# Split-float trunk kernel: VectorE runs four small operations before the next unit's first low part, and one output product moves ahead of four transposes

## The diff under test

In units that lead, VectorE's low part of the next unit's b11 slab is moved behind `seven_add(a, 1)`, `seven_gate(a, 1)`, `seven_act_lo(a, 0)` and `seven_gate(a, 2)`. In the mix of layer 0, the second column block of the second half of the first output slab is issued on TensorE ahead of `y_transposes(1)` instead of behind it. No operation is added or taken away.

```diff
@@ VectorE, seven(a)
                     seven_add(a, 0)
                     next_lo()
                     seven_gate(a, 0)
-                    if leads:
-                        next_lo()
                     seven_add(a, 1)
                     seven_gate(a, 1)
                     seven_act_lo(a, 0)
                     seven_gate(a, 2)
                     if leads:
+                        next_lo()
                         block_add(a + 2, 0)
                         seven_act_lo(a, 1)
                         seven_add(a, 2)
@@ TensorE, mix(l), l == 0
                     scores(l, 2)
                     out_slab(l, 0, 0)
                     out_slab(l, 0, 1, (0,))
+                    out_slab(l, 0, 1, (1,))
                     y_transposes(1)
-                    out_slab(l, 0, 1, (1,))
                     out_slab(l, 1, 0, (0,))
                     attend(l, 2, lambda: out_slab(l, 1, 0, (1,)))
```

## What the kernel has to compute

```python
for layer in range(DEPTH):                       # 2
    xn = rms_norm(h, norm_mix_g[layer])
    ...
        mix = jnp.concatenate([y_a, y_b], axis=-1) @ ab_w_out[j]     # layer 0
    ...
    h = h + mix
    hn = rms_norm(h, norm_ffn_g[layer])
    h = h + (jax.nn.silu(hn @ ffn_w_gate[layer]) * (hn @ ffn_w_up[layer])) @ ffn_w_down[layer]
return rms_norm(h, norm_final_g)
```

## The kernel as it stood

| | |
|---|---|
| median of 3 runs | 554.42 us (554.32 to 554.76) |
| profiled execution, span | 553.8 us |
| TensorE (PE) busy | 547.2 us, 99% |
| VectorE (DVE) busy | 472.1 us, 85% |
| ScalarE (ACT) busy | 349.4 us, 63% |
| granted TensorE clock | nine tenths or more of full speed in all 40 slices |
| low parts (VectorE L1124, 128 x 2048) | mean 2211 ns, 71 of them in the costliest group |
| all waits of the matmuls that the profile lists | 1.4 us |

### Its profile

How to read it: one execution, slowest core, us unless ns; L and a number is a source line. 1 busy time by engine, 2 the same in 40 slices (tenths; PEclk the granted TensorE clock), 3 DMA queues, 4 the chain that set the end, 5 groups by cost and what they waited for, 6 DMA issues and landing times.

```text
span 553.8 us, 7400 instructions
## 1 busy us (share of the span) xinstructions
PE 547.2 (99%) x2790; PEld 461.5 (83%) x2790; DVE 472.1 (85%) x608; ACT 349.4 (63%) x474; POOL 28.0 (5%) x69
## 2 busy tenths in 40 slices
PE   9999999999999999999999999999999999999996
PEld 8899978888888787888888888888888888888885
DVE  5769996899988989978697998977989898998775
ACT  6878774664767577655575376636666676848624
POOL 1200001101010010000000000001010101000000
PEclk9999999999999999999999999999999999999999
DMA  8996445854979979694469522409779797998102
GB/s 291 408 410 210 186 151 200 276 133 117 285 291 231 367 142 377 164 344 153 151 232 362 194 87 76 146 8 317 290 173 335 225 295 268 239 362 219 48 1 76
DMA packets 33012, 122.42 MB, mean 221 GB/s; under 512 B 3793, under 2 KB 4945, under 8 KB 30929
## 3 DMA queue, kind: packets, MB, share of 16 engines
q1 hardware_dynamic: 30528, 105.04, 50.3%
q0 software_dynamic: 2304, 16.78, 15.9%
q10 hardware_dynamic: 144, 0.14, 0.1%
HBM read 120.89 MB, written 1.05 MB: 220 GB/s over the span
## 4 chain that ended last, share of the span: by engine, by line
PE 80%; DVE 14%; DMA 4%; ACT 1%; issue 1%; DVEq 0%; POOLq 0%; ACTq 0%
PE bank L1783 14%; PE bank L1785 14%; PE bank L1784 14%; DVE w_lo L1124 7%; PE bank L2244 6%; PE bank L2245 6%; PE bank L2249 6%; PE bank L1894 4%; PE bank L2216 3%; PE bank L1897 2%; DMA spare<-in_slabs 2%; DMA raw<-in_slabs 2%; PE bank L1844 1%; PE bank L2221 1%; PE bank L1847 1%; PE bank L1840 1%
## 5 line engine op out<-in xcount | busy, mean ns | idle before, releaser
L1124 DVE TENSOR_TENSOR w_lo<-raw,w_hi 128x2048 fp32r<-128x2048 f32 (+2 forms) x71 | 156.3, 2211 | 21.3 <-ACT w_hi L680 19.7
L680 ACT ACTIVATE w_hi<-raw 128x2048 fp32r<-128x2048 f32 (+2 forms) x66 | 120.6, 1842 | 5.1 <-DMA raw<-in_slabs 2.9
L1783 PE MATMUL bank<-w_lo,yT_hi 128*128 128x512 f32 (+1 forms) x226 | 90.8, 402 | 0.0
L1785 PE MATMUL bank<-w_hi,yT_lo 128*128 128x512 f32 (+1 forms) x226 | 87.9, 389 | 0.0
L1784 PE MATMUL bank<-w_hi,yT_hi 128*128 128x512 f32 (+1 forms) x226 | 87.8, 388 | 0.0
L1124 DVE TENSOR_TENSOR w_lo<-sixth_raw,w_hi 128x2048 fp32r<-128x2048 f32 x22 | 50.3, 2285 | 5.5 <-ACT w_hi L680 5.5
L2244 PE MATMUL bank<-w_hi,forms_hi 128*128 128x512 f32 x128 | 50.4, 394 | 0.0
L1783 PEld LDWEIGHTS bank<-w_lo,yT_hi 128*128 128x128 f32 x226 | 42.5, 188 | 9.3 <-DVE yT_lo L1681 1.2
L1785 PEld LDWEIGHTS bank<-w_hi,yT_lo 128*128 128x128 f32 x226 | 42.4, 188 | 9.0
L2245 PE MATMUL bank<-w_hi,forms_lo 128*128 128x512 f32 x128 | 49.9, 390 | 0.0
L1784 PEld LDWEIGHTS bank<-w_hi,yT_hi 128*128 128x128 f32 x226 | 42.6, 188 | 7.6
(11 more groups left out here) (276 smaller groups left out, 1136.2 us busy)
## 6 DMA issues: line engine op xcount, KB each, us to landing
raw<-in_slabs SPq DMA_DIRECT2D x146, 512.0 KB, 8.6
sixth_raw<-in_slabs SPq DMA_DIRECT2D x28, 512.0 KB, 12.6
sixth_raw<-in_slabs POOLq DMA_DIRECT2D x6, 1024.0 KB, 11.1
spare<-in_slabs SPq DMA_DIRECT2D x12, 512.0 KB, 5.0
raw<-in_slabs POOLq DMA_DIRECT2D x6, 1024.0 KB, 9.5
spare<-in_slabs POOLq DMA_DIRECT2D x4, 1024.0 KB, 12.6
raw<-in_slabs SPq DMA_DIRECT2D x5, 256.0 KB, 4.8
h<-in_x SPq DMA_DIRECT2D x2, 512.0 KB, 6.7
```

The source lines that it names most:

```text
L680: A(w_of(s, c), raw_of(r, c), ACT.Copy).then_inc(hi_ready, 1)
L1124: V.tensor_tensor(w_of(s, c, 1), raw_of(preps[s][0], c), w_of(s, c).bitcast(F32), ALU.subtract).then_inc(lo_ready, 1)
L1783: T.matmul(o, st_hi, mv_lo, start=first, stop=False, skip_group_check=onto)
L1785: return T.matmul(o, st_lo, mv_hi, start=False, stop=last, skip_group_check=onto)
```

## Measured

Slower: a run takes 1.5% more time than it did.

| | before | after |
|---|---|---|
| median | 554.42 us | 562.82 us |
| ratio, 95% interval | | 1.0152 (1.014 to 1.0163) |
| span of the profiled execution | 553.8 us | 561.2 us |
| TensorE idle in it (span less busy) | 6.6 us | 12.9 us |

The kernel became 8.4 us slower. The two profiled spans are 7.4 us apart: the profiled execution of before took 555.62 us by its own time, 1.2 us more than the median. Where that lies is shown with the first experiment.

The account below looks back on a forecast made before the run. The prediction took TensorE, busy 99% of the span, to bound the kernel. From 554.4 us it added 3.3 us for layer 1 and 1.6 us for layer 0 and subtracted 0.2 us for the mix: 559.1 us, range 556.2 to 561.0.

Parts of the forecast that it names:

- The mechanism: VectorE in leading units: small operations still end near 457.7, so the moved 2.2 us low part delays the second activation low part.
- Layer 1's term: Layer 1's three leading units: a new TensorE wait of about 1.1 us each for the second activation low part, 3.3 us.
- Layer 0's term: Layer 0's feed-forward, TensorE already held (5.84 us); new path about 6.4 us, so 0.55 us lost three times, 1.6 us.
- The mix's term: Mix: moved product covers at most the 0.6 us wait for the transposes' input, most comes back; 0.2 us gained.

Follow-up runs that it names:

- the first experiment: Against the kernel before, only layer 0's mix output product moved ahead of the transposes, VectorE's order as before; 554.25 us, ratio 0.9998.

## Looking back

### Why the prediction of a slowdown was right and its 559.1 us too small

**Main cause.** VectorE's 2.2 us low part of the next unit's slab (a unit is one call of `seven`) was moved from a place where VectorE would have been idle to one where it delays what TensorE needs. The kernel took 562.82 us instead of 554.42 us. Compared matmul by matmul with the profile of the kernel that has only the mix's part of the change, TensorE falls behind in six equal steps of 1.38 us, one in each unit that is followed by another, 8.3 of the 8.4 us. Each is the wait of the second half's down product for the second activation low part (`seven_act_lo(a, 1)`), which stands on VectorE behind the moved 2.2 us low part and the 2.2 us raw block sum (`block_add(a + 2, 0)`). With the move in layer 1 alone the kernel took 558.46 us against 554.21 us, 4.25 us for three units.

**The mechanism: right.** The prediction said that the small operations moved ahead cannot run early, since the first activation low part needs ScalarE's copy of TensorE's first turn. After the change VectorE stood idle 0.64 us ahead of a gate and 0.72 us ahead of that activation low part. The low part, which had covered this time before, now came behind it. When only the add of partial sums, which waits for nothing, was taken ahead of the low part, the kernel took 554.56 us against 554.21 us, a ratio whose interval (0.9991 to 1.001) holds 1.

**Layer 1's term: 3.3 us forecast, 4.1 us measured.** The prediction took about 6.4 us from TensorE's first turn to the second half's down product, put the wait at 1.1 us, and left out that the matmul stream restarts slowly. The measured stretch is 6.57 us, the wait 1.28 us, and the first matmul interval behind it is 0.11 us longer than the others. Most of the missing time in the stretch lies in one place: the block sum now directly follows the low part of the same slab, whose end it must wait for, and starts 464.58 - 462.20 = 2.38 us behind it, where operations without such a wait follow a low part after 2.20 us. The Trainium skill, VectorE: DVE Perf Modes, section The DRAIN you can't avoid, reports that a semaphore after each of eight copies cost nothing extra. The trace here shows 0.18 us, in all six units, for the block sum that waits for the low part directly ahead of it, and for this pair the measurement decides.

**Layer 0's term: 1.6 us forecast, 4.1 us measured. This is the step that failed.** The prediction charged only 0.55 us a unit, because in the profile before TensorE was already held in layer 0: 5.84 us from first turn to down product in its second unit, against 5.29 us in layer 1. It took that hold as the base for all three units of layer 0. The hold was no property of layer 0. In the very same profile the first unit takes 157.01 - 151.72 = 5.29 us, and in the profile of the kernel with only the mix's part changed the second unit takes 5.30 us too. The hold came with one transfer that landed about 2 us late in the profiled execution, for which ScalarE waited 1.90 us; that execution took 555.62 us where the median was 554.42 us, and 17 of 19 later executions of the same kernel took at most 554.71 us. After the change TensorE takes 6.56 or 6.57 us for this stretch in all six units, so the loss against the median is the full 1.38 us each. Of the missing 2.5 us the wrong base makes 1.6 us (0.55 us in each of three units), and the rest is the same undersized wait as in layer 1.

**The mix's term: a gain of 0.2 us forecast, none measured.** With this part alone the kernel took 554.25 us against 554.21 us, too close to tell 0.2 us either way. In the trace the 0.38 us that TensorE gains at the transposes is waited again for the probabilities, to within 0.01 us: the prediction said that most of it would come back, and all of it did.

**What the wait hid.** With the second activation low part taken ahead of the block sum, the kernel took 559.35 us, still 5.1 us over the 554.21 us beside it: the wait for it vanished, but only 3.3 of the 8.4 us came back. After the change the block sum starts 3.9 us behind the first turn (464.58 - 460.69), and before it 1.6 us. The transfer and ScalarE's copies behind the block sum then hold TensorE up to 1.2 us in a unit; how much of this comes from the late block sums and how much from a transfer that took 10.2 us instead of 8.3 us is not shown. The prediction did not need this second path, but a repair of the first would.

### What to carry to other kernels

An in-order engine with slack hides a long operation for free only where it would otherwise wait; moving short operations ahead of it pays only for those whose inputs are already there, so check each one's releaser in the trace before moving it. Before a wait in one profile is used as the base of a sum, compare it with the same stretch in the sibling units and the profiled execution's own time with the median: a hold that one late transfer made is not there in the typical run. When one wait is taken away, look at which path was next, as here, where 3.3 of 8.4 us came back and not all.

### What the runs showed of the hardware that was not expected

- An operation of VectorE that waits for the one directly ahead of it starts 0.18 us later than one that does not (2.38 us against 2.20 us from start to start behind a 128 x 2048 subtraction, in all six units).
- Behind the waits of 1.28 us the first TensorE interval of the 512-column stream is 0.34 us instead of 0.23 us, so such a wait costs 0.11 us more than its length. Behind the waits of 0.21 to 0.23 us, with the second activation low part ahead of the block sum, it is 0.03 to 0.08 us more.
- Executions with the same order in this stage differ by when one accumulating transfer lands: in layer 0's second unit ScalarE started 10.3 us behind its issue in one profile, after a wait of 1.90 us, and 8.3 us behind it in another, without a wait. TensorE lost 0.56 us in that unit and 0.48 us in the next.
